# The order of fourteen experts' row tiles in a two-lane expert loop: rising number of tiles instead of falling

## The diff under test

The sign of the factor with which the number of tiles enters the key is turned. The key of expert 0 is still the greatest and that of expert 15 the smallest.

```diff
                 pairs = rows(1, 4)[:, 0:NE * NE].rearrange("p (e f) -> p e f", e=NE)
-                ve.scalar_tensor_tensor(by_size, tiles_of, float(NE), tie[:, 16:32], ALU.mult, ALU.add)
+                ve.scalar_tensor_tensor(by_size, tiles_of, -float(NE), tie[:, 16:32], ALU.mult, ALU.add)
                 ve.tensor_reduce(R(18, 63, 64), tiles_of, X, ALU.add)
                 ve.drain()
                 tt(pairs, by_size.unsqueeze(1).to_broadcast([P, NE, NE]), over(by_size, NE), ALU.is_gt)
```

## The program it belongs to

```python
def moe(x, w_router, b_router, w_exp_gate, w_exp_up, w_exp_down):
    ...
    # best group of 4, then the top 2 of its 4 experts; gates: (rows, 16)
    y = jnp.zeros_like(x)
    for e in range(N_EXPERTS):                        # 16 experts
        h = jax.nn.silu(x @ w_exp_gate[e]) * (x @ w_exp_up[e])   # 1024 -> 512
        y = y + gates[:, e:e + 1] * (h @ w_exp_down[e])          # 512 -> 1024
    return y
```

## Where the time went without the edit

| what | value |
|---|---|
| time, median of 3 runs | 1498.93 us (1498.4 to 1505.48) |
| the profiled execution: time, span | 1506.39 us, 1504.6 us |
| TensorE busy | 1427.7 us (95%) |
| VectorE busy | 601.4 us (40%) |
| ScalarE busy | 276.7 us (18%) |
| DMA, mean over the span | 212 GB/s, 319.47 MB |
| gate and up products, front lane | 800 matmuls of 128x64 by 128x512, 25 rounds in both layers |
| chain that ended last: TensorE, DMA | 82%, 5% |

### One profiled run, no edit

How to read it: one execution, slowest core, us unless ns; L and a number is a source line. 1 busy time by engine, 2 the same in 40 slices (tenths; PEclk the granted TensorE clock), 3 DMA queues, 4 the chain that set the end, 5 groups by cost and what they waited for, 6 DMA issues and landing times.

```text
span 1504.6 us, 20579 instructions
## 1 busy us (share of the span) xinstructions
PE 1427.7 (95%) x6978; PEld 739.5 (49%) x6978; DVE 601.4 (40%) x1224; ACT 276.7 (18%) x671; POOL 118.4 (8%) x137
## 2 busy tenths in 40 slices
PE   8999999999799999998999999999988999999898
PEld 3787446554234444443456874465543444433344
DVE  5086774444401101115550777744544101101366
ACT  1201245212100000001121112452121100000112
POOL 2100000110000000003000000001100000000300
PEclk8999999899899999998999999999999999999999
DMA  9614011344479999957031131113434899999821
GB/s 294 257 64 160 6 56 60 140 183 143 141 313 426 427 426 427 393 223 278 23 126 59 56 130 45 56 60 141 186 141 141 317 427 426 427 427 427 329 86 46
DMA packets 80940, 319.47 MB, mean 212 GB/s; under 512 B 12684, under 2 KB 15044, under 8 KB 56300
## 3 DMA queue, kind: packets, MB, share of 16 engines
q1 hardware_dynamic: 66772, 272.19, 46.2%
q0 software_dynamic: 9280, 29.68, 5.4%
q10 hardware_dynamic: 4824, 16.75, 2.8%
HBM read 429.21 MB, written 29.67 MB: 305 GB/s over the span
## 4 chain that ended last, share of the span: by engine, by line
PE 82%; DVE 5%; DMA 5%; issue 2%; ACT 2%; SPq 1%; DVEq 1%; POOL 1%; ACTq 0%; POOLq 0%
PE psum L1343 18%; PE psum L950 12%; PE psum L1370 9%; PE psum L1009 8%; PE psum L1423 8%; PE psum L1206 7%; PE psum L922 4%; DMA region<-in_w_exp_up_dram 3%; PE psum L887 2%; PE psum L1344 2%; PE psum L866 1%; PE psum L1257 1%; PE psum L1322 1%; PE psum L994 1%; DMA region<-in_w_exp_down_dram 1%
## 5 line engine op out<-in xcount | busy, mean ns | idle before, releaser
L1343 PE MATMUL psum<-ring,xT 128*64 128x512 f32 x800 | 356.1, 597 | 10.5 <-DMA region<-in_w_exp_gate_dram 5.3
L1344 PE MATMUL psum<-region,xT 128*64 128x512 f32 x800 | 356.9, 598 | 0.0
L1343 PEld LDWEIGHTS psum<-ring,xT 128*64 128x64 f32 x800 | 107.6, 138 | 211.8 <-issue 211.7
L1370 PE MATMUL psum<-ring,region 128*64 128x512 f32 x400 | 178.0, 597 | 4.1 <-issue 2.5
L1371 PE MATMUL psum<-region 128*64 128x512 f32 x400 | 178.1, 597 | 0.0
L950 PE MATMUL psum<-xT,ring 128*128 128x272 f32 x768 | 176.5, 393 | 0.0
L950 PEld LDWEIGHTS psum<-xT,ring 128*128 128x128 f32 x768 | 145.8, 190 | 30.1
L2214 DVE COPY region<-psum 128x512 f32<-128x512 f32 x23 | 15.9, 691 | 322.5 <-PE psum L1371 322.5
L1009 PE MATMUL psum<-ring,xT 128*128 128x512 f32 (+1 forms) x288 | 134.2, 609 | 7.2 <-DVE region L1863 7.2
L1423 PE MATMUL psum<-ring,xT 128*128 128x512 f32 x256 | 116.7, 611 | 1.5 <-issue 1.5
L773 POOL TENSOR_TENSOR rr<-rq,half 128x1 f32<-128x1 f32 (+4 forms) x41 | 56.8, 1386 | 738.1 <-DVE rq L1729 277.8
(11 more groups left out here) (288 smaller groups left out, 1491.0 us busy)
## 6 DMA issues: line engine op xcount, KB each, us to landing
region<-in_w_exp_gate_dram SPq DMA_DIRECT2D x54, 1024.0 KB
ring<-in_w_exp_gate_dram SPq DMA_DIRECT2D x54, 1024.0 KB
region<-in_w_exp_up_dram SPq DMA_DIRECT2D x54, 1024.0 KB
ring<-in_w_exp_up_dram SPq DMA_DIRECT2D x54, 1024.0 KB
ring<-in_w_exp_down_dram SPq DMA_DIRECT2D x54, 1024.0 KB
region<-in_w_exp_down_dram SPq DMA_DIRECT2D x54, 1024.0 KB
ring<-in_w_in_dram SPq DMA_DIRECT2D x24, 1024.0 KB, 9.1
expert_results<-region ACTq DMA_DIRECT2D x23, 512.0 KB, 7.7
```

Of the source, the lines that this page charges most:

```text
L1343: pe.matmul(bank[b][front, :], xeT[:, kc, front], ring[:, BLOCK_SLOT[u], kc % 4, :], start=kc == 0, stop=kc == KC - 1)
L1344: m = pe.matmul(bank[b][last, :], xeT[:, kc, last], back[:, UNIT_ROOM[u], kc % 4, :], start=kc == 0, stop=kc == KC - 1)
L1370: pe.matmul(bank[5 + half][front, :], hT[:, 2 * n + q, front], ring[:, BLOCK_SLOT[u], 2 * q + half, :], start=n + q == 0, stop=n + q == 2)
```

## Timing with the edit

New time over old: 1.0032, so close to no change.

| | before | after |
|---|---|---|
| median, 20 runs each | 1501.7 us | 1505.32 us |
| profiled span | 1504.6 us | 1507.9 us |

The ratio of after to before is 1.0032, with a 95% interval of 1.0019 to 1.0045: 0.3% slower. The ratio is taken from fast runs alone, without one run of the kernel before that took 2122.24 us; the medians by themselves are 3.6 us or 0.24% apart. But for the sign of one factor the program is the same, instruction for instruction; the numbers that routing computes differ.

What follows compares the result with a forecast made beforehand. In the expert rounds TensorE was taken as the bound, DMA engines close behind. Layer 1 unchanged, layer 2 another 4.2 us plus about 1 us for the last down weights: 1504 us, range 1498.5 to 1510, within 0.5% at 0.75.

Steps and rivals of the forecast that it cites:

- each expert's tiles: Layer 1: two for first and last, seven ones, six twos, a three; layer 2: three first, two last, ten ones, three twos, a three.
- The price of one more round with two loads: Layer 2's loop: alternating run has four doubles (rounds 5, 7, 9, 11) where it had three, costing another 4.2 us.
- the last down weights, now double: End of layer 2: the last down weights, double with nothing to hide them, cost about 1 us.
- each pair of rounds with three loads: Layer 2: two rounds with three loads move 21 MB, 49.1 us at 427 GB/s against 44.9 us of TensorE, 4.2 us short.
- the fourth pair: Layer 2's loop: rising order's fourth double in the alternating run, charged another 4.2 us.
- The strongest counter-argument: Layer 2: if the double at round 3 fed the later backlog, the waits vanish and the time is 1494.5 us.

## Looking back

### Why the prediction was right

**The loads were read rightly from the issues.** The prediction worked out each expert's tiles from the time that a conditional load holds SyncE's queue, 0.33 us where it is taken and 0.08 us where it is skipped, and from the tiles the number of experts loaded in each round under rising order: unchanged in layer 1, where only the lanes exchange; in layer 2 the same 14 experts, but from round 2 on as 1,1,1,2,1,2,1,2,1,2 in place of 1,2,1,1,2,1,2,1,2,1. The trace after shows exactly these.

**Main cause: layer 2's rising order leaves the DMA engines partly idle in three quiet early rounds and makes the alternation of one and two loads run through to the last round.** The DMA engines moved 326, 330 and 397 GB/s in those rounds, where falling order moved 375, 426 and 427. A lane holds one expert and frees a piece only when a round has read it, so the quiet rounds could not fetch ahead. Then four rounds with two experts come in alternation instead of three, at 424 to 426 GB/s, and TensorE waits: from the copy of round 2's turned rows to the last copy of the last down product layer 2 takes 244.1 us instead of 238.0. The Trainium skill's page "HBM Reference", section "Specifications (TRN2)", says that a core streaming alone measures about 425 GB/s, bounded by its 16 DMA engines, and gives about 358 GB/s to each core where both of a pair stream; this one-core trace agrees with the first number, at up to 427 GB/s.

**That it is layer 2, and bytes, is shown.** With rising order in layer 2 alone the kernel took 1505.31 us (ratio 1.0023, 1.0008 to 1.0038), with the same stretch at 244.3 us; in layer 1 alone 1500.56 us (0.9998, 0.998 to 1.0016). With half of each down load left out in layer 2's loop, the stretch took 233.49 us in falling and 233.50 us in rising order, each of its rounds 22.46 us. Some 0.7 us of the 6.1 (an estimate, worked out in the last part) may belong to the exchange of lanes and not to the pattern of loads.

**The sum came out (1504 us or +0.34% said; +0.32% by the ratio, +0.24% by the medians), but its terms were off in both directions, and that the net is so near is in part luck.** The price of one more round with two loads was put at 4.2 us, from 21 MB in two rounds against 44.9 us of TensorE, and that of the last down weights, now double, at about 1 us: 5.2 us. Measured, the loop lost 6.1 us more. The last down product took 9.9 us from its turned hidden rows to the last copy, against 7.9 us, so that term was 2.0 us; the waits for weights in the rounds before it, four late ones instead of two and once more in the last round, make up the other 4.1 us. What the prediction left out lies behind the loop: there VectorE had been waiting for tile 0's stored rows until 1.4 us past the last copy. The later copy hides that wait, and from the last copy to the end the time fell from 87.9 to 86.2 us. So 4.4 us net, beside 5.2 us said.

One step was taken without a reason. At 4.2 us for each pair of rounds with three loads, the three pairs of falling order would have lost 12.6 us, and they lost 4.4; the rest was presumably hidden by what had been loaded ahead of them. The prediction charges the fourth pair in full, as if this lead were as great in both orders. The 4.1 us fit, but no run varies the lead alone.

**The strongest counter-argument fell.** It held that rising order never needs more experts by any round than falling order, so that, if the early double load had fed the later backlog, the waits of layer 2 would vanish (1494.5 us). The count is right, but it helps only if a quiet round can work ahead. The three quiet rounds at 326, 330 and 397 GB/s, and then four late rounds instead of two, show that here it could not work far enough ahead.

### What to carry to other kernels

When an expert's weights are single-buffered per lane, do not count total loads or loads needed by a certain round; count bytes over each run of rounds against the compute time of the same run, and treat DMA time in a round with nothing to fetch as lost. Here the order that spread heavy and light rounds from the start wasted less than the one that put the light rounds together; where a heavy load ends the loop, check what the stage behind it was waiting for anyway, since part of the loss can hide there.

### What the runs showed that was not expected

Exchanging the lanes seems not to be quite free. From 435 to 615 us, with the DMA share at 1.01, the DMA engines moved 425 GB/s in both layer-1 loops with rising order and 427 GB/s in the four with falling order, and layer 1 lost 5.3 us to late rounds in each of the former against 4.2 to 4.8 us in the latter. Half a per cent of 180 us is 0.9 us, of the size of that difference. The saturated rounds of layer 2 show the same step: 425 GB/s in the two loops with rising order and full loads (from 1250 to 1407 us), 427 in the two with falling order (from 1205 to 1382 us). Over the 157 us of the former that is an estimated 0.7 us, which the kernel after would pay for the exchange and not for the pattern of loads. Whether the destination, the order of issue or the place of the experts in memory does it was not tried; it is below what the times resolve (ratio 0.9998, 0.998 to 1.0016, with rising order in layer 1 alone).

The skipped issues are readable as such: a conditional DMA that is not taken stays on SyncE for 0.07 to 0.10 us, a taken one for 0.33 to 0.49 us, mostly 0.33, so here a trace without any values shows the data-dependent schedule.
